# Masks of the NSA attention added to the scores on the tensor engine instead of the vector engine

### What is the reference?

```python
s = jnp.where(mask[:, :, None], s, NEG)             # selected: tok <= query; 8 of 8 blocks chosen
p = jax.nn.softmax(s.reshape(...), axis=-1)
...
mask_w = (diff >= 0) & (diff < WINDOW) & (key_t[:, None, :] >= 0)     # WINDOW = 256
s_w = jnp.where(mask_w[None, :, None, None], s_w, NEG)                # NEG = -1e30
p_w = jax.nn.softmax(s_w, axis=-1).astype(vb.dtype)
o = g[..., 0, :] * o_c + g[..., 1, :] * o_s + g[..., 2, :] * o_w
```

### Which lines change?

In attention 3 DVE no longer adds the masks. Instead PE, right behind each head's score product, multiplies the unit matrix with the mask into the same columns of the same bank, adding to what is there. The product of the scores no longer closes the sum; the last mask product does, and the last one of the second head signals `scores_made`. Attention 2 (MLA) keeps the additions on DVE, and the compressed steps keep theirs.

```diff
@@ maxes, DVE
-                    for lo, mask in x["masks"]:
+                    for lo, mask in x["masks"] if which <= DEPTH else ():
                         n = mask.shape[-1]
                         seq(dve.tensor_tensor(both[:, :, lo:lo + n], both[:, :, lo:lo + n],
                                               mask.unsqueeze(1).to_broadcast([P, 2, n]), ALU.add))
@@ scores, PE
                         for j in range(2):
                             q, k = x["sets"][j]
-                            ins = pe.matmul(score_bank(2 * s + j)[:, 0:x["w"]], q, k, start=True, stop=True)
+                            on_pe = x["masks"] if which > DEPTH else ()
+                            ins = pe.matmul(score_bank(2 * s + j)[:, 0:x["w"]], q, k, start=True, stop=not on_pe)
+                            for i, (lo, mask) in enumerate(on_pe):
+                                ins = pe.matmul(score_bank(2 * s + j)[:, lo:lo + P], C("ident"), mask, start=False,
+                                                stop=i + 1 == len(on_pe))
                     ins.then_inc(sem("scores_made"), 1)
```

### What did one profiled run look like?

The page is one execution under the profiler, slowest core; times in us unless marked ns, Lnnn a source line. Parts: engine busy times, 40 slices in busy tenths (PEclk is TensorE's granted clock), DMA queues, the critical chain, the costliest instruction groups (busy, mean ns, idle before and its releaser), DMA issues.

```text
span 2648.7 us, 30519 instructions
## 1 busy us (share of the span) xinstructions
PE 2552.8 (96%) x12025; PEld 2060.4 (78%) x12025; DVE 1397.7 (53%) x2003; ACT 922.6 (35%) x1329; POOL 37.0 (1%) x63
## 2 busy tenths in 40 slices
PE   6999999999999999999999999989999899999999
PEld 5778887888887877888788888768777557788887
DVE  4555456555556545645654455554654566533433
ACT  4432233322334443223332233444543443332222
POOL 5000000000000000000000000000000000000000
PEclk9999999999999999999999999999999899999999
DMA  3122222444442212222233333222221001232222
GB/s 140 64 80 96 96 87 88 151 143 143 143 143 96 100 64 80 94 91 88 94 135 128 111 119 120 89 88 82 94 96 65 31 33 62 69 108 96 95 96 95
DMA packets 37413, 257.72 MB, mean 97 GB/s; under 512 B 4144, under 2 KB 4400, under 8 KB 6832
## 3 DMA queue, kind: packets, MB, share of 16 engines
q1 hardware_dynamic: 32544, 227.11, 24.9%
q10 hardware_dynamic: 4720, 28.97, 3.2%
q0 software_dynamic: 32, 0.00, 0.0%
HBM read 253.97 MB, written 2.10 MB: 97 GB/s over the span
## 4 chain that ended last, share of the span: by engine, by line
PE 89%; DVE 7%; ACT 3%; issue 1%; DMA 0%; SPq 0%; DVEq 0%; ACTq 0%
PE ps L1739 61%; PE ps L1763 8%; PE ps L1796 5%; PE ps L1936 5%; PE ps L1880 2%; PE ps L1920 2%; DVE w_lo L985 1%; PE ps L1901 1%; PE ps L2139 1%; DVE small L1147 1%; ACT pads L574 1%; DVE pads L1186 1%; DVE T L1092 1%; ACT w_hi L494 1%; DVE ps L1145 0%
## 5 line engine op out<-in xcount | busy, mean ns | idle before, releaser
L985 DVE TENSOR_TENSOR w_lo<-raw,w_hi 128x2048 fp32r<-128x2048 f32 x210 | 481.6, 2293 | 345.7 <-ACT w_hi L494 284.2
L1739 PE MATMUL ps<-a_hi,w_hi 128*128 128x512 f32 x1416 | 554.2, 391 | 4.3 <-DVE qt L1212 1.6
L1739 PE MATMUL ps<-a_hi,w_lo 128*128 128x512 f32 x1416 | 551.2, 389 | 0.0
L1739 PE MATMUL ps<-a_lo,w_hi 128*128 128x512 f32 x1416 | 551.1, 389 | 0.0
L494 ACT ACTIVATE w_hi<-raw 128x2048 fp32r<-128x2048 f32 x200 | 381.5, 1908 | 417.6 <-PE ps L1739 353.8
L1739 PEld LDWEIGHTS ps<-a_hi,w_hi 128*128 128x128 f32 x1416 | 265.3, 187 | 63.0 <-issue 5.1
L1739 PEld LDWEIGHTS ps<-a_hi,w_lo 128*128 128x128 f32 x1416 | 265.3, 187 | 56.0
L1739 PEld LDWEIGHTS ps<-a_lo,w_hi 128*128 128x128 f32 x1416 | 265.3, 187 | 55.9 <-issue 1.0
L1739 PE MATMUL ps<-f_hi,w_hi 128*128 128x512 f32 x708 | 276.9, 391 | 2.4 <-DVE w_lo L985 2.4
L1739 PE MATMUL ps<-f_hi,w_lo 128*128 128x512 f32 x708 | 275.6, 389 | 0.0
L1739 PE MATMUL ps<-f_lo,w_hi 128*128 128x512 f32 x708 | 275.5, 389 | 0.0
(11 more groups left out here) (323 smaller groups left out, 3534.8 us busy)
## 6 DMA issues: line engine op xcount, KB each, us to landing
raw<-weights SPq DMA_DIRECT2D x210, 1024.0 KB, 4.8
ada_w<-ada ACTq DMA_DIRECT2D x24, 1024.0 KB, 4.9
h<-x_t SPq DMA_DIRECT2D x4, 512.0 KB, 5.3
merged<-cmp_w SPq DMA_DIRECT2D x2, 1024.0 KB, 5.8
out<-h SPq DMA_DIRECT2D x8, 256.0 KB, 2.0
pads<-p_t ACTq DMA_DIRECT2D x2, 512.0 KB, 4.0
kt<-cmp_w ACTq DMA_DIRECT2D x1, 1024.0 KB, 5.0
qx<-cmp_w ACTq DMA_DIRECT2D x1, 1024.0 KB, 8.2
```

What stands on the lines that cost most here:

```text
L985: dve.tensor_tensor(w_lo[n % 2][:, :], raw[n % 2][:, :], w_hi[n % 2][:, :].bitcast(F32), ALU.subtract).then_inc(sem("lo_made"), 1)
L1739: ins = pe.matmul(dst, a[i], b[j], start=done == 0, stop=done == total - 1)
```

### What were the times without the change?

| | us |
|---|---|
| median of 3 runs | 2645.69 (2643.75 to 2648.53) |
| the profiled execution | 2650.46 |
| its span, first to last instruction | 2648.7 |
| NSA attention in it | 2057.2 to 2206.0 |
| PE busy over the span | 2552.8 (96%) |
| DVE busy over the span | 1397.7 (53%) |
| ACT busy over the span | 922.6 (35%) |
| mean granted TensorE clock | 0.987 |

### What was predicted before the run?

DVE's loop was taken to bound attention 3, PE close beside it; 48.2 us of added PE work less 21.8 given back makes 26 us longer, 2676 us on the profiled execution, 2672 on the median; range 2655 to 2692.

### Faster or slower?

Run time went up by 1.1%.

The changed kernel takes 2673.61 us (median of 4 runs, 2672.51 to 2674.85), the kernel before 2644.72 (2641.69 to 2648.53): ratio 1.0109, 95% interval 1.0096 to 1.0123. It is 28.9 us slower; the forecast was 2672 us. The profiled execution after has 2673.58 us and a span of 2671.8, 23.1 us over the profiled one of before, which was itself 5.7 us above its median.

What follows compares the result with a forecast made beforehand.

Steps and rivals of the forecast that it cites:

- The bound: Attention 3: DVE's loop with ACT is ahead by little, PE right beside it, waiting only 17 of 149 us.
- (a): Mask products added to PE's order in attention 3: 80 products of 0.228 us, 18.2 us.
- (b): Lost overlap of the two heads' score products on PE: 0.213 us per 128 columns, 16.2 us.
- (c): Second change of the array's rows between scores and masks in each of 32 steps: 0.43 us each, 13.8 us.
- The sum in a step: PE work one mask step adds: 0.213 x w/128 + 0.43 + 0.456 us, 1.1 us at one block.
- What it gives back: PE's waits for gate and `weigh` and the slow clock behind them in attention 3: 21.8 us given back.
- the 2.4 us charged to the start: Two steps in the 6 us at half clock near the NSA stretch's start cost double: -2.4 us.
- The 10 us: Gain if the two slow-clock stretches, 19 us and their edges at half speed, go with the waits over 2 us.
- 1 (slow clock stays): The two half-speed stretches remain or come elsewhere: 42 us longer, 2688 us; chance 0.20.
- 2 (second entry cheap): The second change of rows costs nothing or half: 12 us longer, 2658 us; chance 0.13.
- 3 (heads keep overlapping): Second head's scores start during the first head's mask: 5 us faster, about 2640 us; chance 0.06 with rival 4.
- 4 (PE stays hidden): PE hides behind the loop, the additions' 18.4 us are simply gone: 2627 us; chance 0.06 with rival 3.

Runs made afterwards that it cites:

- pairs version: The changed kernel with only the order of products on PE changed: both heads' scores first, then both heads' masks; 2645.52 us, ratio 1.0001 to the kernel before.

### Why was the prediction right, point by point?

- **The bound.** DVE's loop ahead, PE right beside it: shown. Without the additions PE's waits fall from 16.2 to 5.9 us and 14.5 of the 18.4 us show; with masks on PE the additions are worth 3.6 us.
- **(a), 18.2 us.** 160 records at 0.118 us are 18.9 us of PE's order; 14.9 us of it showed over the kernel without masks; most of the rest went into PE's last waits, which fell from 5.9 to 2.7 us.
- **(b), 16.2 us.** 15.7 us, measured alone.
- **(c), 13.8 us.** 15.1 us with the small products that make the change, an estimated 11.5 to 13.4 without; in the step shown 0.46 us of row change against 0.43.
- **The sum in a step.** At 512 columns and one mask it was 0.213 x 4 + 0.43 + 0.456 = 1.74 us. The rows give 2.77 + 0.80 + 0.32 from the transposes to the second product of the piece, against 1.06 + 0.84 + 0.33: 1.66 us.
- **What it gives back.** The waits gave 17.0 - 3.3 = 13.7 us (14.2 forecast), and both long slow stretches went, as said. In the profiled pair the stretch grew by 22.1 us, forecast 26. The step's price was a little dear, and the 2.4 us charged to the start did not come: the slow clock near the start costs 3.4 us in either profile (2 us times what the clock lacks to 1.00, added up over the slices of 2 us).
- **The size that was off** is the clock's share in the step from profile to median. The 10 us were read from an execution at clock 0.987; the 21 runs of before have clocks up to 0.992, so a typical one probably had less to give back, which no profile of such a run shows. Between profiles the change costs 23 us, between medians 29. Adding the profile's difference to the median was not clean; one error made the change 3 us too dear, the other 6 us too cheap, and in part they cancel. That the measured time came within 2 us of 2672 is luck; that the three parts have nearly the sizes forecast is not.
- **The rivals.** 1 (slow clock stays): no, 1.00 from 2071 on. 2 (second entry cheap): no, 15.1 us, or 11.5 at least without the small products. 3 (heads keep overlapping): no in the changed kernel, and the version in which they do is the pairs version, whose median is that of before: the 5 us forecast for this rival rested on the same slow profile. 4 (PE stays hidden): no.

### What carries over to other kernels?

Before moving work from an engine that leads by little to the one behind it, add up the follower's idle time: that, and what full clock gives back if those waits held it down, is all that is free. On TensorE count not only the product but what its shape does to its neighbours: here the full-array product between two 64-row products cost more by its place (28 us) than all the mask products themselves (15 us), and putting it behind both removed that. A difference read from one profile belongs to that execution; before it is added to a median, look where in the spread the profiled one lies.

### What did the runs show of the hardware that was not expected?

- An fp32r product of 128 columns takes 0.125 us where one of 512 takes 0.24 (from the second product of the piece to the third), so a quarter of the columns costs half of the time. What holds the small one is not shown.
- The same kernel's executions lie 8 us apart (2642 to 2650) with the granted clock at 0.992 to 0.987, and what sets the clock of each is only seen in part. PE's waits of 2.1 and 2.2 us for the gate were followed by 10 and 9 us at the 1.2 GHz level in two profiles of before; in the third the same second wait was followed by some 3 us. With the waits gone the clock stayed at 2.4 GHz from the end of the slow start on.
